# A two-layer transformer pass on one core: first expert's gather moved into the routing stage, expert tail and output projection reordered

**Profiler page.** How to read it: one execution, slowest core, us unless ns; L and a number is a source line. 1 busy time by engine, 2 the same in 40 slices (tenths; PEclk the granted TensorE clock), 3 DMA queues, 4 the chain that set the end, 5 groups by cost and what they waited for, 6 DMA issues and landing times. The chain is left out here.

```text
span 3645.1 us, 39524 instructions
## 1 busy us (share of the span) xinstructions
PE 3345.6 (92%) x13960; PEld 2295.4 (63%) x13960; DVE 2895.8 (79%) x4735; ACT 1395.4 (38%) x1719; POOL 717.1 (20%) x720
## 2 busy tenths in 40 slices
PE   7999979999999999997999999988888888888876
PEld 4878757878787878774878777744444444433432
DVE  5777579999999999994896364688888888888886
ACT  2235347777777777773222452111111111111111
POOL 0001000000000000001000000244445444444442
PEclk9999989999999999998999999999999989999999
DMA  7422179999999999994223112799999999999998
GB/s 275 155 82 99 34 256 374 378 375 377 377 374 378 374 380 371 382 373 173 93 84 125 69 47 97 283 415 422 417 421 416 415 410 412 415 418 406 419 421 343
DMA packets 253754, 1105.99 MB, mean 303 GB/s; under 512 B 21073, under 2 KB 30673, under 8 KB 187729
## 3 DMA queue, kind: packets, MB, share of 16 engines
q1 hardware_dynamic: 166258, 521.20, 39.1%
q0 software_dynamic: 80640, 562.07, 37.6%
q10 hardware_dynamic: 6720, 20.97, 1.4%
HBM read 1071.15 MB, written 33.03 MB: 303 GB/s over the span
## 5 line engine op out<-in xcount | busy, mean ns | idle before, releaser
L1737 DVE TENSOR_TENSOR moe_w_lo<-ring,moe_w_hi 128x2048 fp32r<-128x2048 f32 x384 | 861.2, 2284 | 38.0 <-ACT moe_w_hi L1651 38.0
L1651 ACT ACTIVATE moe_w_hi<-ring 128x2048 fp32r<-128x2048 f32 x384 | 713.9, 1913 | 120.0 <-DMA ring<-in_exp_w 79.8
L2446 PE MATMUL last_banks<-last_rows_b,ring 128*128 128x512 f32 x1024 | 506.2, 642 | 118.2 <-DVE ring L2628 118.1
L2446 PE MATMUL last_banks<-last_rows_a,ring 128*128 128x512 f32 x1024 | 483.3, 616 | 88.2 <-DVE ring L2628 87.9
L2532 ACT ACTIVATE last_gelu<-last_dot 128x2 f32<-128x2 f32 (+1 forms) x257 | 52.2, 203 | 1112.4 <-DVE last_dot L2625 1112.2
L2446 PEld LDWEIGHTS last_banks<-last_rows_b,ring 128*128 128x128 f32 x1024 | 200.3, 204 | 398.2 <-issue 215.2
L2446 PEld LDWEIGHTS last_banks<-last_rows_a,ring 128*128 128x128 f32 x1024 | 190.6, 195 | 335.2 <-issue 205.8
L2327 POOL DMA_INDIRECT last_rows_a<-in_peer_uv,last_ids x256 | 282.9, 1105 | 527.2 <-PE last_banks L2446 335.5
L2327 POOL DMA_INDIRECT last_rows_b<-in_peer_uv,last_ids x256 | 293.2, 1145 | 373.2 <-PE last_banks L2446 353.5
L1512 POOL COPY moe_col<-slots 128x1 uint32 (+1 forms) x32 | 52.6, 1643 | 1061.1 <-PE moe_tp L1543 959.0
L2628 DVE TENSOR_SCALAR ring<-consts_sb,last_gelu,last_gates 128x128 f32<-128x128 f32 x512 | 161.9, 389 | 75.8 <-ACT last_gelu L2532 74.9
(11 more groups left out here) (490 smaller groups left out, 6470.6 us busy)
## 6 DMA issues: line engine op xcount, KB each, us to landing
ring<-in_exp_w SPq DMA_DIRECT2D x384, 1024.0 KB, 7.2
ring<-in_w_in SPq DMA_DIRECT2D x38, 1024.0 KB, 5.0
y_rows<-moe_y ACTq DMA_DIRECT2D x32, 512.0 KB, 6.9
z<-in_ada_w SPq DMA_DIRECT2D x12, 1024.0 KB, 7.4
ring<-in_ada_w SPq DMA_DIRECT2D x4, 2048.0 KB, 14.6
ring<-in_w_out SPq DMA_DIRECT2D x8, 1024.0 KB, 5.0
y_rows<-spare SPq DMA_DIRECT2D x1, 7680.0 KB, 25.6
ring<-in_ada_w SPq DMA_DIRECT2D x4, 1024.0 KB, 9.1
```

The source lines that it names most:

```text
L1651: nc.scalar.activation(w_hi[:, slot, :], env.ring[:, slot, :], ACT.Copy).then_inc(hi_done, 1)
L1737: nc.vector.tensor_tensor(w_lo[:, slot, :], env.ring[:, slot, :], w_hi[:, slot, :].bitcast(F32), ALU.subtract).then_inc(lo_done, 1)
L2446: last = nc.tensor.matmul(sums(t)[:, q, :], diag[:, n % SL], slot(n)[:, D + q * W:D + (q + 1) * W], start=first, stop=final)
```

**Starting point.**

| | us |
|---|---|
| time, median of 3 runs | 3643.59 (3643.42 to 3650.45) |
| the profiled execution, its own time | 3646.93 |
| its span | 3645.1 |
| TensorE matmul busy | 3345.6 (92%) |
| VectorE busy | 2895.8 (79%) |
| ScalarE busy | 1395.4 (38%) |
| GpSimd busy | 717.1 (20%) |

**Reference program.**

```python
def sparse_moe(h, router_w, router_b, w1, b1, w2, b2):      # 32 experts, top 4 of them for each token
    logits = hf @ router_w + router_b
    top_val, top_idx = lax.top_k(logits, TOP_K)
    gate = jax.nn.softmax(top_val, axis=-1)
...
    def expert_block(args):                                 # blocks of 128 rows, sorted by expert
        e, toks, wts = args
        u = hf[toks] @ w1[e] + b1[e]
        g_, lin = u[:, :D_FF], u[:, D_FF:]
        g_ = jnp.minimum(g_, SWIGLU_LIMIT)
        lin = jnp.clip(lin, -SWIGLU_LIMIT, SWIGLU_LIMIT)
        y = ((lin + 1.0) * g_ * jax.nn.sigmoid(SWIGLU_ALPHA * g_)) @ w2[e] + b2[e]
        return y * wts[:, None]
...
def second_block(x, ...):
    h = rmsnorm(x, norm1_g)
...
    mix = (jax.nn.sigmoid(g_a) * ya + jax.nn.sigmoid(g_b) * yb) @ w_out
    x = x + mix
    x = x + peer_ffn(rmsnorm(x, norm2_g), peer_wq, peer_k1, peer_k2, peer_u, peer_v)
    return rmsnorm(x, normf_g)
```

**Change tried.** The gather of expert 0's rows is issued by GpSimd at the end of the routing stage, into a place whose address both stages share, as soon as `slots` is written and the rows are stored. In the expert stage the rows of expert 0 are rounded and subtracted after one weight piece instead of four. Runs of `keep_busy` in the routing grow or are added (4 to 6, 5 and 3 new ones), and those at the start of the experts shrink (6 to 2 and 4 to 1). The last step of the experts takes the order g of 31, l of 31, y of 30, y of 31 instead of g of 31, y of 30, l of 31, y of 31. In the output projection the product (column half 1, row half 0) of tile 0 comes first and waits for the first five of the eight transposed parts, and VectorE's whole choice for the first head comes ahead of one addition.

```diff
+        slots_ready = sem("slots_ready")
+        first_xg, first_col = gather_place(nc, "out1", m["rows_at"])
...
+            pool.wait_ge(slots_ready, 1)
+            nc.gpsimd.tensor_copy(first_col[:], m["slots"][:, 0:1]).then_inc(m["col_ready"], 1)
+            pool.wait_ge(m["col_ready"], 1)
+            pool.wait_ge(stored, 16 * NT)
+            nc.gpsimd.indirect_dma_start(first_xg[:], None, m["h_dram"], bass.IndirectOffsetOnAxis(first_col[:, 0:1], 0)).then_inc(m["gathered"], 16)
...
-            keep_busy(nc, env, acc[:, 0, :], 4)
+            keep_busy(nc, env, acc[:, 0, :], 6)
             turn_h(NT - 1)
             route_tile(NT - 1)
...
             pe.wait_ge(acc_free, NT - 1)
+            keep_busy(nc, env, acc[:, 0, :], 5)
             for n in range(N):
                 if n % (N // 2) == 0:
                     pe.wait_ge(celled, n // (N // 2) + 1)
                 last = nc.tensor.matmul(rows_ps, of_slot[:, n, :], of_block[:, n].rearrange("p c b -> p (c b)"), start=(n == 0), stop=(n == N - 1))
             last.then_inc(placed, 1)
+            keep_busy(nc, env, acc[:, 1, :], 3)
...
             chain(nc.vector.scalar_tensor_tensor(m["slots"][:], rows_ps[:, NB:2 * NB], float(P), rows_lo[:], ALU.mult, ALU.add))
+            dve.sem_inc(slots_ready, 1)
...
+def gather_place(nc, name, at):
+    return nc.alloc_sbuf_tensor_at(f"{name}_xg", [P, D], F32, offset=at), nc.alloc_sbuf_tensor_at(f"{name}_col", [P, 1], U32, offset=at + 4 * D)
...
+        sb("rows_room", [P, D + 8])
+        xg, col = gather_place(nc, "moe", rows_at)
...
+        ending = order[0:4] + order[8:12] + order[4:8]
...
-            stream(N_EXP - 2, 0)
+            stream(N_EXP - 2, 0, ending)
...
-            gather(0)
...
+            def last_step(i):
+
+                b = i + 1
+                pe.wait_ge(x_lo, b * 2 + 2)
+                pe.wait_ge(glu_done, b)
+                for j in range(4):
+                    chunk(at(i, j), slot_of(0, j), j, xt[1], glu_ps)
+                    if j == 1:
+                        turn_hidden(i)
+                pe.wait_ge(pick_ready, b + 1)
+                bias(glu_ps, 1, 0).then_inc(g_done, 1)
+                pe.wait_ge(lin_done, b)
+                for j in range(4):
+                    chunk(at(i, 4 + j), slot_of(0, 4 + j), j, xt[1], lin_ps)
+                bias(lin_ps, 1, FF).then_inc(l_done, 1)
+                pe.wait_ge(h_lo, b * 2)
+                pe.wait_ge(y_moved, b)
+                for j in range(4):
+                    chunk(at(i, 8 + j), slot_of(0, 8 + j), j, hidt, yp)
+                    if j == 1:
+                        turn_hidden(b)
+                pe.wait_ge(h_lo, b * 2 + 2)
+                pe.wait_ge(y_moved, b + 1)
+                for j in range(4):
+                    chunk(at(b, j), slot_of(1, j), j, xt[0], yp)
+
-            keep_busy(nc, env, glu_ps[:, 0, :], 6)
+            keep_busy(nc, env, glu_ps[:, 0, :], 2)
             turn_rows(0)
-            keep_busy(nc, env, glu_ps[:, 0, :], 4)
+            keep_busy(nc, env, glu_ps[:, 0, :], 1)
             pe.wait_ge(x_lo, 2)
...
-            steady(N_EXP - 2, 0, True)
-            e = N_EXP - 1
-            turn_hidden(e)
-            pe.wait_ge(h_lo, e * 2 + 2)
-            pe.wait_ge(y_moved, e + 1)
-            for j in range(4):
-                chunk(at(e, j), slot_of(1, j), j, hidt, yp)
+                    steady(i2 * 2 + par, par)
+            last_step(N_EXP - 2)
...
+            def last_step(i):
+
+                b = i + 1
+                for j in range(12):
+                    round_chunk(slot_of(0, j), (at(i, j) // SL + 1) * 16)
+                    if j == 5:
+                        round_hidden(i)
+                    if j == 8:
+                        gate_of(b)
+                for j in range(4):
+                    round_chunk(slot_of(1, j), (at(b, j) // SL + 1) * 16)
+                    if j == 1:
+                        round_hidden(b, xt[0])
+                rows_out(i, at(i, 12))
+                rows_out(b, at(b, 4))
...
-            for j in range(4):
-                round_chunk(j, 16)
+            round_chunk(0, 16)
             round_rows(0, 0)
-            for j in range(4, 7):
+            for j in range(1, 7):
                 round_chunk(j, 16)
             gate_of(0)
...
+            def last_step(i):
+
+                b = i + 1
+                pick_row(b, 1)
+                for j in range(12):
+                    rest_of_chunk(at(i, j), slot_of(0, j))
+                    if j == 2:
+                        hidden(i)
+                    if j == 5:
+                        rest_of_hidden(i)
+                    if j == 6:
+                        clip_glu(b)
+                    if j == 9:
+                        gate_glu(b)
+                        hidden(b)
+                rest_of_hidden(b, xt[0])
+                for j in range(4):
+                    rest_of_chunk(at(b, j), slot_of(1, j))
+
...
             pick_row(0, 0)
-            for j in range(4):
+            rest_of_chunk(0, 0)
+            rest_of_rows(0, 0)
+            for j in range(1, 6):
                 rest_of_chunk(j, j)
-            rest_of_rows(0, 0)
-            rest_of_chunk(4, 4)
-            rest_of_chunk(5, 5)
...
-            pe.wait_ge(lo_ok, 2 * KC)
-            w = {(0, 1): pieces.take(pe)}
+            w = {}
...
+            w[0, 1], w[1, 0] = pieces.take(pe), pieces.take(pe)
+            pe.wait_ge(lo_ok, KC + 5)
+            mix(1, 0, 0, every)
+            pe.wait_ge(lo_ok, 2 * KC)
             mix(0, 1, 0, every).then_inc(done, 1)
-            w[1, 0], w[1, 1] = pieces.take(pe), pieces.take(pe)
-            mix(1, 0, 0, every)
+            w[1, 1] = pieces.take(pe)
             mix(1, 1, 0, every).then_inc(done, 1)
             mix(0, 1, 1, every).then_inc(done, 1)
...
             add_mix(0, 2)
-            choose(0, 0)
+            for i in range(4):
+                choose(0, i)
             dve.wait_ge(pieces.used, n_pieces - 2)
             add_mix(0, 3)
-            for i in range(1, 4):
-                choose(0, i)
             dve.wait_ge(done, out_done + 5)
```

More of the change, by code:

```diff
@@ L1444, in _, with expert_blocks @@
             chain(nc.vector.tensor_copy(m["n_over"][:], n_groups))
-def expert_blocks(env, slots, over_expert, n_over, row_pick, parts, h_dram, y_dram, landed):
+def gather_place(nc, name, at):
+    return nc.alloc_sbuf_tensor_at(f"{name}_xg", [P, D], F32, offset=at), nc.alloc_sbuf_tensor_at(f"{name}_col", [P, 1], U32, offset=at + 4 * D)
+def expert_blocks(env, slots, over_expert, n_over, row_pick, parts, h_dram, y_dram, landed, rows_at, col_ready, gathered):
     nc, d = env.nc, env.d
@@ L1461, in expert_blocks @@
     with ctx:
-        xg = sb("xg", [P, D]); col = sb("col", [P, 1], U32)
+        assert rows_at == -(-nc.sbuf_base // 32) * 32
+        sb("rows_room", [P, D + 8])
+        xg, col = gather_place(nc, "moe", rows_at)
         xt = [[sb(f"xt_hi_{u}", [P, KC, P], F32R), sb(f"xt_lo_{u}", [P, KC, P], F32R)] for u in "ab"]
@@ L1470, in expert_blocks @@
         glu_ps = ps("glu_ps", [P, 2, W]); lin_ps = ps("lin_ps", [P, 2, W]); yp = ps("yp", [P, 2, W]); tp = ps("tp", [P, 2, W])
-        (used, hi_done, lo_done, col_ready, gathered, x_turn, x_hi, x_lo, g_done, l_done, glu_done, sig_done, gated, lin_done, hid_done,
+        (used, hi_done, lo_done, x_turn, x_hi, x_lo, g_done, l_done, glu_done, sig_done, gated, lin_done, hid_done,
          h_turn, h_hi, h_lo, pick_ready, y_moved, stored, tick) = (sem(n) for n in (
-            "used", "hi_done", "lo_done", "col_ready", "gathered", "x_turn", "x_hi", "x_lo", "g_done", "l_done", "glu_done", "sig_done",
+            "used", "hi_done", "lo_done", "x_turn", "x_hi", "x_lo", "g_done", "l_done", "glu_done", "sig_done",
             "gated", "lin_done", "hid_done", "h_turn", "h_hi", "h_lo", "pick_ready", "y_moved", "stored", "tick"))
@@ L1483, in _, with stream @@
         def _(sp):
-            def stream(i, par):
-                for j, (kind, n) in enumerate(order):
+            def stream(i, par, kinds=order):
+                for j, (kind, n) in enumerate(kinds):
                     sp.wait_ge(used, 12 * i + j + 1)
@@ L1568, in bias, with steady @@
                 return last
-            def steady(i, par, last_one):
+            def steady(i, par):
                 b, u = i + 1, 1 - par
@@ L1584, in steady @@
                     chunk(at(i, 4 + j), slot_of(par, 4 + j), j, hidt, yp)
-                    if j == 0 and not last_one:
+                    if j == 0:
                         turn_rows(b + 1)
@@ L1605, in _ @@
                 for par in range(2):
-                    steady(i2 * 2 + par, par, False)
-            steady(N_EXP - 2, 0, True)
-            e = N_EXP - 1
-            turn_hidden(e)
-            pe.wait_ge(h_lo, e * 2 + 2)
-            pe.wait_ge(y_moved, e + 1)
-            for j in range(4):
-                chunk(at(e, j), slot_of(1, j), j, hidt, yp)
```

(38 more changed lines are left out.)

**After the run.** The edit hardly moved the run time (-0.4%).

| | before | after |
|---|---|---|
| median, us | 3648.81 | 3633.73 |
| lowest to highest, us | 3643.42 to 3655.27 | 3627.71 to 3639.43 |
| runs | 6 | 6 |
| span of the profiled execution, us | 3645.1 | 3625.9 |
| mean granted clock | 0.972 | 0.978 |

The ratio is 0.996 with a 95% interval of 0.9949 to 0.997: a gain of 15.1 us by the medians. (Three more runs of before raised its median from the 3643.59 us shown above.) One execution differs from the next by several microseconds, so the gain of each part is read from stretches between two events of one trace, not from positions in the span.

A forecast was written before the change was run, and what follows sets the result against it. At all three places the path to the end was taken to run through TensorE; 8.5 (routing and first expert) + 6.2 (last expert) + 1.8 (output projection) = 16.5 us, so 3627 us, range 3618 to 3636 us.

The forecast's parts named there:

- `slots` 2.4 us earlier by the clock: End of routing: at full clock the last tile's router product (3.62 us) and transposes halve, so `slots` comes some 2.4 us earlier.
- First product about 10 us after `slots`: First expert: gather issued about 1.5 us after `slots` instead of 5.5; first product expected at about 10 us, not 16.6.
- forecast shift of 6.6 us: First expert: the first product starts 6.6 us earlier after `slots`, and this stays since its four pieces take 12 us at TensorE's pace.
- 0.5 us less by the clock in the gate half: First expert: 0.5 us taken off the gain in case the clock is still low there.
- One weight piece ahead of the rows: First expert, VectorE: the gathered rows need one weight piece ahead of them, not four; part of the expected 6.6 us.
- The shift stays through 31 experts: First expert onward: the 6.6 us by which the first product comes earlier stays, at TensorE's pace.
- 6.2 us at the tail: Last expert: with y of expert 30 in between, 7.5 us of waiting vanish, less 1.3 us for the shared bank: 6.2 us.
- the pause while y of expert 30 is copied out of the bank: Last expert: the second y product waits for a copy of 1.02 us and its signals, 1.3 us in all.
- 1.8 us at the output projection: Output projection: the 1.9 us wait is filled by the other half's product, 1.8 us.
- the earlier choice gives nothing more: Output projection: the earlier choice adds no gain, as the end of the products gates the row stream.
- Slower by way of the memory layer: Memory layer: its 1.3 ms of gathers running 2% slower would give about 3652 us; chance of slower 0.02.
- the routing and first expert: Routing and first expert together: 8.5 us gained, from `slots` 2.4 us earlier and a 6.6 us shift, less 0.5 us.

**Why the sum was near and one of its terms was not.**

The measured gain of 15.1 us (11 to 19 by the interval) has one largest cause: in the new order of the last step, y of expert 30 (its product with the second matrix) stands between the last expert's linear half and that expert's own y, so TensorE no longer waits for the last expert's hidden rows. The waits of 2.6 and 2.3 us in the kernel before, and the 5.3 us at a clock of 0.51 behind them, are gone. With this order alone put back the kernel took 3639.5 us, 5.7 more than the changed one, and the stretch from VectorE's clip of the last gate half to the last copy of y took 42.2 us, against 36.3 us in the changed kernel; it was 42.0 and 42.6 us in two profiles of the kernel before. That is 5.7 to 6.3 us.

The other parts, from stretches of the changed kernel against those of the kernel before and of kernels with one part put back, are: the dummy matmuls in the routing 1.6 to 2.8 us up to `slots` (the write of each expert's token list, at the routing's end), the first expert 2.7 us (up to 3.7 in other executions of the same order), the output projection 1.8 to 3.3 us, of which 1.5 to 3.0 reach the memory layer. For the profiled pair, the two executions whose spans differ by 19.2 us, the four add up to 13.3 us (2.8, 2.7, 6.3, 1.5); against the second profile of the kernel before they add up to 13.4 (2.0, 2.7, 5.7, 3.0). The other 5.9 us of the pair are not shown to be work of the change: 3.1 us arose ahead of the last tile of the routing, where two executions of the kernel before differ by 10.8, and 3.2 us in the memory layer, which took 1304.1 and 1301.3 us in those two executions; the stages between tail and projection took 0.4 us more.

The steps of the forecast of 3627 us, a gain of 16.5 us:

- **`slots` 2.4 us earlier by the clock: right.** It was 2.8 us in the profiled pair, and 2.0 against the other profile of the kernel before. With the dummies put back as they were, an idle stretch of 2.33 us stood ahead of the last tile's transposes and the 16 router matmuls took 3.62 us; with six dummies the stretch is 0.61 us and they take 1.97. The transposes halved only in the profiled pair: with the old dummies they took 1.97 us in one execution and 1.09 in two. The trace of the kernel before shows a mean granted clock of 0.50 between 475 and 491 us and of 1.00 between 504 and 516 us: the two levels, 1.2 and 2.4 GHz. The Trainium skill, "TensorE: Matmul & The Clock Gate", Part 1, says that the low clock is the default state and that activity releases it; the traces agree, with matmul times of 3.62 and 1.97 us for the same work.
- **First product about 10 us after `slots`: wrong, it was 13.4, counted as the forecast did from the end of that write.** The forecast shift of 6.6 us came out as 3.25, and 2.7 at the end of the gate half, where the forecast had 6.1 with its allowance for the clock. The step that failed is the start of the expert stage, which the forecast did not name: a shift of 6.6 us is about what three weight pieces less take on VectorE (2.2 us each), with the stage 4.6 us after `slots` as before. It follows the early gather instead: in all five profiled kernels that issue a gather at the end of the routing stage, the next stage starts 5.74 to 5.85 us after the issue, though TensorE's last work ends anywhere from 2.0 to 7.2 us before the stage; the rows land 4.3 to 4.4 us after the issue. With the gather moved back into the expert stage, that stage started 1.3 us sooner after `slots`, 1.34 us behind the last dummy matmul. A smaller miss came next: the two dummies ahead of the transposes, for which the sum had no term, ran near the low clock in four of these five executions and took 3.3 to 3.5 us, with the rows already there. In the changed kernel they made VectorE wait 0.92 us for the rounded rows; in the three others with one weight piece ahead of the rows it waited 0.4 us or less.
- **0.5 us less by the clock in the gate half: the size was right, the cause was not.** The half took 12.5 us instead of 12.0, but at a mean granted clock of 1.00; TensorE waited for VectorE's rest of the second weight piece, which now comes behind the rows.
- **One weight piece ahead of the rows: right in kind, and what carries the first expert.** With four pieces put back the first product started 12.2 us after the stage, as in the kernel before, instead of 6.6. With the early gather undone the first gate half ended 1.6 us later after `slots`, and about 1.0 of that goes with low-clock dummies in that one execution (an estimate from its rows).
- **The shift stays through 31 experts: right.** From the first clip to the last there are 1112.4 us in every kernel.
- **6.2 us at the tail: right**, 6.3 in the profiled pair and 5.7 against the other profile of the kernel before; the pause while y of expert 30 is copied out of the bank that both y products use was put at 1.3 us and measured 1.16.
- **1.8 us at the output projection: right in the profiled pair (1.75), too small as a rule.** In two of three executions with the old order the clock fell behind the wait of 1.9 us and the stretch to the last addition was 47.5 us instead of 46.0; in five executions with the new order it was 44.2. At the first gelu of the memory layer the profiled pair has 1.5 us of the 1.75. That the earlier choice gives nothing more was right: with it undone, together with the order of the products, the memory layer took 1301.85 us, against 1300.9 to 1302.0 in the other changed kernels.
- **Slower by way of the memory layer: did not happen.** It took 1300.9 to 1302.0 us in six kernels with the change or most of it.

The time is inside the range because only one of three terms was wrong, the routing and first expert, with 5.5 us in the profiled pair instead of 8.5, and that is partly luck: the stretches give 13.3 or 13.4 us, the medians 15.1, nearer to the forecast by the spread of single executions, and other executions of the kernel before lost up to 1.5 us more at the projection than its first profile showed. What was not settled: whether the stage's end waits for the gather's data to land or for work of GpSimd that the trace does not record. GpSimd's own record of the gather ends after 1.11 us. By the Trainium skill, "Perfetto Trace Analysis", DMA Instruction — SWDGE (GPSIMD), that record ends when the descriptors are written and not when the data has moved; the trace agrees in so far as the landing comes 4.4 us after the issue. What the shorter runs of dummies at the start of the experts are worth stays open too: no run took them back alone.

**What to carry to other kernels.**

A gather issued by GpSimd ahead of a barrier of all engines can become what the barrier waits for: count from its issue (5.8 us here) and not from the other engines' last work. With it issued behind the barrier the kernel took 3636.3 us, against 3633.7, which the spread does not tell apart; an earlier issue was not tried. Where a pipeline of two products runs dry at its end, exchange the order of the last steps so that independent work stands between the last operand and its use. A wait of TensorE of about 2 us can cost nearly twice its length, by the clock behind it, so fill it with real products where there are some.

**What the runs showed of the hardware.**

- In this program the next stage starts 5.74 to 5.85 us after the issue of a 128-row gather at the end of a stage (five executions); without one it starts 1.34 to 1.58 us after the last recorded operation of any engine (three executions).
- After a wait of 1.90 us, in a stretch in which TensorE had been busy, its clock fell to half within four matmuls in two of three executions, at a cost of 1.5 us, and stayed up in the third. In the changed kernel it stayed up after a wait of 1.16 us at the tail and after one of 2.16 us behind the first group of transposes of the output projection, where the matmuls went on at one every 0.23 us: the length of the wait alone does not decide it.
- Dummy matmuls differ in price from one execution to the next: the three behind the placing, six records, took 2.81 us in the changed kernel and 4.50 to 5.46 us in four others.
